# A two-block transformer kernel on one core: a later modulation step, regrouped branch splits, and a joint release of two PSUM pairs

## The chip, the cores and the metric

The kernel runs on 1 core of one Trainium2 chip. The metric is the device time of one execution in microseconds (us). Before the change the median of 3 runs is 1881.95 us (1880.67 to 1885.56). The core's engines appear under their short names: PE (matrix products, and PEld for its weight loads), DVE (vector work), ACT (activations and copies), POOL (here only small loads and fills), SP (issues the weight loads to the DMA engines).

## The reference

Two blocks run one after the other on a sequence of 256 tokens of width 1024, each with 2 layers. All three edits lie in the first block, whose layer is, cut to what matters:

```python
mod = (c_act @ w_ada + b_ada)[:, None, :]
sh1, sc1, g1, sh2, sc2, g2 = jnp.split(mod, 6, axis=-1)
h = rmsnorm(x, norm1_w) * (1 + sc1) + sh1
u = h @ w_in                       # 1024 x 5632: pool, conv, q, k, v, gates
...
gates = jax.nn.sigmoid(gate_logits).reshape(B, S, N_BRANCH, D)
merged = (gates[:, :, 0] * (y_pool @ p_pool)
          + gates[:, :, 1] * (y_conv @ p_conv)
          + gates[:, :, 2] * (y_attn @ p_attn))
x = x + g1 * (merged @ w_out)
h2 = rmsnorm(x, norm2_w) * (1 + sc2) + sh2
x = x + g2 * ((jax.nn.silu(h2 @ w_gate) * (h2 @ w_up)) @ w_down)
```

The feed-forward width is 2816. The second block (three kinds of attention, then 16 experts of which each token takes 2) is the same code before and after.

## The kernel before, in words

All weights are float32. A product is made exact enough by splitting each operand into a high and a low part: ACT copies a loaded tile `raw` into `whi` (a rounding copy), DVE subtracts to get `wlo`, and PE forms three matmuls for each pair of tiles: high by high, high by low, low by high.

The unit of work is a *step* `s`. In a layer of the first block the steps are numbered by constants: from `S_WIN` (the 22 steps of `w_in`, two for each 512 columns), `S_BR` (4 steps of the three branch projections), `S_OUT` (4 of `w_out`), `S_FF` (24 of gate and up: for each of 6 blocks of columns two steps of gate, then two of up), `S_DOWN` (the steps of `w_down`). One step is one load of about 1 MB by SP into one of 3 slots of `raw`, one `split` on ACT (whi), one `split` on DVE (wlo), and `product(s)` on PE: 24 matmuls. The other loads of the ring, `w_ada`, take turns with them where the table `AFTER` says so; DVE multiplies such a tile into `acc` right after its split (two instructions, `ada`). There are 3 buffers of whi and wlo (`SPLIT`), so ACT writes whi of step s+3 only after `product(s)`.

A *job* is one 512-column result. It fills a pair of PSUM banks, `gp[:, q % 2]` for job q: so there are two pairs, 0 and 1, which jobs use in turn. PE waits on `pair_free[q % 2]` before the first matmul of a job, and that count rises by 2 for each job once its result has been read.

Each engine runs its own list in the order of the code, and a wait holds everything behind it on that engine. No scheduler moves anything; the order around the change is written out by hand:

- **`take_mod(vec)`** on DVE reads the sums that PE made of `acc` (`sum_mod(vec)`) and adds the bias. For vec 3 it is one instruction on 128x8 elements. PE's `turn`s (16 transposes of the q and k columns, after `product(10)`) wait for `qk_ready` and for `mod_taken` to have counted this step, as they write the same PSUM bank.
- **The branch steps.** ACT makes six sigmoids of the gates (L872), with the copies of two transposed pieces (`bt_hi`, L785) and four splits among them. DVE reads each branch job with `merge(b, n)` (L1393, and an addition L1397 or L1399), which frees its PSUM pair. After the last merge PE transposes the second half of `merged`, ACT copies it (`xt_hi`), DVE makes the low part with `lows` (L1267), and only then does `product(S_OUT)` start.
- **Feed-forward.** Gate job q = `J_FF + 2j` is odd and lies in pair 1, the up job that follows in pair 0. ACT applies Silu to the gate pair into `sg` (L901) and then frees pair 1. DVE multiplies the up pair by `sg` into `ab` (L1507) and then frees pair 0. PE transposes `ab` (`turn_ab(j)`) after the two gate steps of the next block. The first job of `w_down` again lies in pair 1, its second in pair 0.

Of the kernel before, what the change touches and what calls it, by code (L numbers as in the profile page):

```python
# [59 lines left out]
S_BR = S_WIN + 2 * WIN_JOBS  # L60
S_OUT = S_BR + 4
# [173 lines left out]
def program(nc, A, out):  # L235
    with ExitStack() as top:
# [172 lines left out]
        pair_free = [counted(f"pair_free{p}", 2 * PAIR_USES[p], 2, 2 * PAIR2_USES[p]) for p in range(2)]  # L409
# [42 lines left out]
        silu_done = counted("silu_done", FF_BLOCKS)  # L452
# [304 lines left out]
        def _(act):  # L757
# [13 lines left out]
            for l in range(LAYERS):  # L771
                def split(s, l=l):
                    g = G_OF["split", s]
                    _, units, cols = weights(("split", s), l)

                    act.wait_ge(*landed[g % RAW].at(l, 16 * (g // RAW + 1)))

                    act.wait_ge(*w_used.at(l, s + 1 - SPLIT))
                    act.activation(slot(whi, s % SPLIT, units, cols), slot(raw, g % RAW, units, cols),  # L779
                                   ACT.Copy).then_inc(hi_done.sem, 1)  # L780
# [88 lines left out]
                for i in range(6):  # L869

                    act.wait_ge(*pair_free[(5 + i) % 2].at(l, 2 * ((5 + i) // 2) + 2))
                    act.activation(gl[:, :, COLS * i:COLS * (i + 1)], gl[:, :, COLS * i:COLS * (i + 1)], ACT.Sigmoid).then_inc(gates_ready.sem, 1)  # L872
                    if i == 1:
                        for b in range(2):
                            high_plain(2 + b, X_ATT + b, bt_hi[:, 4 + 2 * b:6 + 2 * b, :])
                    if i % 2:
                        split(S_BR + i // 2 + 2)
                split(S_OUT + 1)
                for b in range(4):
                    high_plain(b, X_MERGE + b, xt_hi[:, 2 * b:2 * b + 2, :])  # L880
                for s in range(S_OUT, S_FF):
# [6 lines left out]
                for s in range(S_FF, S_DOWN):  # L888
                    split(s + 2)
                    j, r = divmod(s - S_FF, 4)  # L890
                    wide = min(COLS, FF - COLS * j)
                    if r == 2:
                        if j >= 1:
                            for b in range(2):
                                high_plain(2 * ((j - 1) % 2) + b, X_ACT + 2 * (j - 1) + b, at_hi[:, 4 * (j - 1) + 2 * b:4 * (j - 1) + 2 * b + 2, :])

                            act.wait_ge(*ab_ready.at(l, j))
                        q = J_FF + 2 * j

                        act.wait_ge(*w_used.at(l, JOB_END[q] + 1))  # L900
                        act.activation(sg[:, :, 0:wide], gp[:, q % 2, :, 0:wide], ACT.Silu).then_inc(silu_done.sem, 1)  # L901
                        act.wait_ge(*silu_done.at(l, j + 1))
                        act.sem_inc(pair_free[q % 2].sem, 2)
                for s in range(S_DOWN, S_LAYER - 2):
                    split(s + 2)
                    if s == S_DOWN + 1:
# [11 lines left out]
            for l in range(LAYERS):  # L918
# [28 lines left out]
                for s in range(S2_UQ):  # L947
                    split(s + 2)
                    if s % 2:
                        j = s // 2  # L950
# [21 lines left out]
                for s in range(S2_UQ, S2_OUT):  # L972
                    split(s + 2)
                    q = J2_UQ + s - S2_UQ
# [4 lines left out]
                for i in range(AJ + 4):  # L979
# [5 lines left out]
                    j = i - 2  # L985
# [9 lines left out]
                    j = i - 3  # L995
# [87 lines left out]
        def _(dve):  # L1083
# [46 lines left out]
            for l in range(LAYERS):  # L1130
# [79 lines left out]
                def take_mod(vec, l=l):  # L1210

                    dve.wait_ge(*acc_read.at(l, vec + 1))
                    if vec in (2, 5):
                        i = vec // 3

                        dve.wait_ge(*grow_in.at(l, 32))
                        b = MOD_BANK[vec]
                        dve.tensor_tensor(grow[:, i, :], mp[:, b:b + 2, :].rearrange("p a n -> p (a n)"), grow[:, i, :], ALU.add).then_inc(mod_taken.sem, 1)
                    else:
                        src = gp[:, 0, vec, 0:KD] if l == 0 and vec < 2 else mp[:, MOD_BANK[vec], 0:KD]  # L1220
                        dve.tensor_tensor(modc[:, vec, :], src, pcol[:, l, KD * vec:KD * (vec + 1)], ALU.add).then_inc(mod_taken.sem, 1)
# [212 lines left out]
                    dve.wait_ge(params_in, PARAMS)  # L1434
                qkcur, poolcur = qkw[:, l, :, :], poolw[:, l, :, :]
                for s in range(10):
                    if s == 9:
                        take_mod(3)
                    split(s + 2)
                    if s % 2:  # L1440
                        take_w_in(s // 2)
                    if l == 0 and s == 0:
                        angles()
                    if l == 0 and s == 3:
                        rope()
                    if 5 <= s < 9:
                        qk_norm_rope(s - 5)
                    if s == 7:
                        take_mod(2)
# [3 lines left out]
                dve.tensor_tensor(cu, cu, u[:, :, 4 * COLS + 256:5 * COLS], ALU.mult).then_inc(cu_ready.sem, 1)  # L1453
                for i in range(12):
                    split(10 + i + 2)
                    if 0 <= i - 4 < HEADS:
                        take_o(i - 4)
                    if 0 <= i - 2 < HEADS:
                        soft_max(i - 2)
                    if i == 5:  # L1460
                        pool_windows()
                    if i == 7:
                        short_conv()
# [16 lines left out]
                low(X_CONV, bt_hi[:, 2:4, :], bt_lo[:, 2:4, :])  # L1480
                lows(X_ATT, 2, (bt_hi, bt_lo), 4, 2)
                for s in range(S_BR, S_OUT):
                    for q, _, _, _, _, _, _ in group_jobs(s):
                        merge((q - J_BR) // 2, (q - J_BR) % 2)
                    split(s + 2)
                lows(X_MERGE, 4, (xt_hi, xt_lo), 0)
                for s in range(S_OUT, S_FF):
                    split(s + 2)
# [5 lines left out]
                for s in range(S_FF, S_DOWN):  # L1494
                    split(s + 2)
                    j, r = divmod(s - S_FF, 4)
                    wide = min(COLS, FF - COLS * j)
                    if s == S_FF + 7:
                        take_mod(5)
                    if r == 2 and j >= 1:  # L1500
                        lows(X_ACT + 2 * (j - 1), 2, (at_hi, at_lo), 4 * (j - 1), 2 * ((j - 1) % 2))
                    if r == 3:
                        q = J_FF + 2 * j + 1

                        dve.wait_ge(*w_used.at(l, JOB_END[q] + 1))
                        dve.wait_ge(*silu_done.at(l, j + 1))
                        dve.tensor_tensor(ab[:, :, 0:wide], gp[:, q % 2, :, 0:wide], sg[:, :, 0:wide], ALU.mult).then_inc(ab_ready.sem, 1)  # L1507
                        dve.wait_ge(*ab_ready.at(l, j + 1))
                        dve.sem_inc(pair_free[q % 2].sem, 2)
                for s in range(S_DOWN, S_LAYER - 2):  # L1510
                    split(s + 2)
                    if s == S_DOWN + 1:
                        lows(X_ACT + 2 * (FF_BLOCKS - 1), 1, (at_hi, at_lo), FF_CHUNKS - 2, 2)
                    if s == S_DOWN + 5 and l < LAYERS - 1:
                        take_mod(0, l + 1)
                        take_mod(1, l + 1)
                        norm_columns(0, 0, l + 1)
# [55 lines left out]
            for l in range(LAYERS):  # L1573
# [35 lines left out]
                for s in range(S2_UQ):  # L1609
                    split2(s + 2, l)  # L1610
                    if s % 2:
                        j = s // 2
# [792 lines left out]
```

## Time and profile before

| | before |
|---|---|
| median of 3 runs | 1881.95 us |
| profiled execution | 1881.95 us |
| its span in the trace | 1880.2 us (1.75 us lie around it) |
| PE busy | 1619.5 us, 86% of the span |
| DVE busy | 943.0 us, 50% |
| ACT busy | 616.0 us, 33% |
| DMA | 427.65 MB, 227 GB/s over the span |
| first block | up to about 926 us of the span |

In a row of the timeline the first number is the start in us from the start of the span, the second the length; then engine, line of the kernel, operation, what is written and read, the tile's shape and the count. A bracket at the end gives how long the engine had been idle and what ended that. `[1.88 <-DVE u L1393]` says: idle 1.88 us, until DVE's instruction of line 1393 that writes `u` was done. Matmuls of PE overlap, so for them the distance between two starts counts, not the length: 0.227 us for a matmul of 512 columns at the full clock, and thus 5.44 us from one product of 24 to the next. PEclk is the granted clock as a share of full speed (2.4 GHz); it has two levels, 1 and 0.5 (1.2 GHz), and a number between them is a mean over a stretch.

### The profile page before, as it was taken

What the parts mean: (1) busy time and instruction counts of PE and PEld (TensorE: products, weight loads), DVE (VectorE), ACT (ScalarE), POOL (GpSimd) and SP (SyncE); (2) the same over time, 40 slices, a digit from 0 to 9 for tenths busy, and PEclk for the clock granted to TensorE, in tenths of its full rate; (3) what the DMA queues carried; (4) which work ended last, traced back from release to release, by engine and by line L of the source; (5) the groups of instructions that cost most, each with busy time, mean ns of one, the idle gap of its engine ahead of it and who ended that gap; (6) DMA issues with size and microseconds to landing.
All of it is one profiled execution on the core that took longest, in us unless ns stands there. A gap on an engine that the chain in (4) does not pass through costs nothing.

```text
span 1880.2 us, 19165 instructions
## 1 busy us (share of the span) xinstructions
PE 1619.5 (86%) x7639; PEld 1123.2 (60%) x7639; DVE 943.0 (50%) x1394; ACT 616.0 (33%) x871; POOL 29.5 (2%) x59
## 2 busy tenths in 40 slices
PE   2889879999699987999796967999969696899995
PEld 1677757788577766888585754333328575433331
DVE  5896667854587766554555653111135574211102
ACT  1335633442334444443243711111124371111111
POOL 2000000000000000000100000000000000000000
PEclk8999998999799988999897978999989797899998
DMA  9685346855587443655553065999965306599994
GB/s 331 228 284 183 134 157 224 310 182 179 176 294 264 140 134 121 230 177 189 173 173 123 1 225 194 387 386 386 387 250 183 123 1 245 194 387 386 386 387 184
DMA packets 199019, 427.65 MB, mean 227 GB/s; under 512 B 8056, under 2 KB 16432, under 8 KB 198928
## 3 DMA queue, kind: packets, MB, share of 16 engines
q1 hardware_dynamic: 195344, 417.43, 63.0%
q0 software_dynamic: 3360, 8.87, 1.7%
q8 instruction: 64, 1.05, 0.2%
q14 instruction: 27, 0.22, 0.0%
q10 hardware_dynamic: 224, 0.07, 0.0%
HBM read 425.30 MB, written 1.05 MB: 227 GB/s over the span
## 4 chain that ended last, share of the span: by engine, by line
PE 40%; SPq 13%; DVE 7%; DMA 2%; ACT 1%; issue 1%; DVEq 0%
SPq L680 13%; PE gp L1934 12%; PE gp L2106 8%; PE gp L2267 8%; PE gp L2252 2%; DMA raw_deep<-in_exp_w_down 2%; PE mp L2298 1%; PE mp L2125 1%; PE mp L2164 1%; PE mp L2175 1%; PE mp L2174 1%; PE mp L2183 1%; DVE stats L1547 1%; DVE x L1563 1%; PE mp L2196 0%
## 5 line engine op out<-in xcount | busy, mean ns | idle before, releaser
L1200 DVE TENSOR_TENSOR wlo<-raw,whi 128x2048 fp32r<-128x2048 f32 (+1 forms) x132 | 289.6, 2194 | 225.2 <-ACT whi L779 223.9
L779 ACT ACTIVATE whi<-raw 128x2048 fp32r<-128x2048 f32 (+1 forms) x132 | 242.1, 1835 | 370.5 <-PE gp L1934 207.2
L1934 PE MATMUL gp<-whi,xt_hi 128*128 128x512 f32 (+1 forms) x800 | 318.9, 399 | 31.6 <-DVE xt_lo L1249 14.1
L1934 PE MATMUL gp<-wlo,xt_hi 128*128 128x512 f32 (+1 forms) x800 | 312.8, 391 | 0.0
L1934 PE MATMUL gp<-whi,xt_lo 128*128 128x512 f32 (+1 forms) x800 | 312.4, 391 | 0.0
L1934 PEld LDWEIGHTS gp<-whi,xt_hi 128*128 128x128 f32 x800 | 155.5, 194 | 71.8 <-DVE wlo L1200 16.8
L1934 PEld LDWEIGHTS gp<-whi,xt_lo 128*128 128x128 f32 x800 | 155.3, 194 | 31.3
L1934 PEld LDWEIGHTS gp<-wlo,xt_hi 128*128 128x128 f32 x800 | 155.5, 194 | 29.3 <-issue 0.2
L1805 DVE TENSOR_SCALAR pr<-slots,key,dg 128x128 f32<-128x128 f32 x64 | 19.3, 344 | 261.0 <-PE gp L2288 261.0
L1110 DVE SCALAR_TENSOR_TENSOR acc<-raw,cact,acc 128x1024 f32<-128x1024 f32 x69 | 88.5, 1282 | 3.4 <-DMA raw<-in_w_ada 2.0
L1127 DVE TENSOR_TENSOR wlo<-raw,whi 128x2048 fp32r<-128x2048 f32 (+3 forms) x36 | 68.3, 1907 | 41.2 <-ACT whi L925 40.6
L1819 DVE TENSOR_TENSOR pr<-pr,gp 64x512 f32<-64x512 f32 x32 | 21.7, 679 | 125.5 <-ACT pr L1030 125.5
L2106 PE MATMUL gp<-whi,xt_hi 128*128 128x512 f32 (+1 forms) x224 | 84.3, 376 | 0.0
L2106 PE MATMUL gp<-wlo,xt_hi 128*128 128x512 f32 (+1 forms) x224 | 83.6, 373 | 0.0
L2106 PE MATMUL gp<-whi,xt_lo 128*128 128x512 f32 (+1 forms) x224 | 83.6, 373 | 0.0
L2252 PE MATMUL gp<-pr,x 128*128 128x256 f32 x256 | 65.7, 406 | 6.7 <-DVE pr L1797 6.7
L1024 ACT ACTIVATE cgc<-gp 128x256 f32<-128x256 f32 x32 | 12.3, 384 | 178.3 <-PE gp L2288 178.3
L2267 PE MATMUL gp<-raw_deep,pr 128*64 128x512 f32 x288 | 65.8, 598 | 4.6 <-DMA raw_deep<-in_exp_w_down 3.1
L925 ACT ACTIVATE whi<-raw 128x2048 fp32r<-128x2048 f32 (+3 forms) x36 | 57.7, 1604 | 36.5 <-PE gp L2106 31.0
L1934 PE MATMUL gp<-whi,at_hi 128*128 128x512 f32 x176 | 69.4, 394 | 0.0
L1934 PE MATMUL gp<-whi,at_lo 128*128 128x512 f32 x176 | 69.3, 394 | 0.0
L1934 PE MATMUL gp<-wlo,at_hi 128*128 128x512 f32 x176 | 69.3, 394 | 0.0
(379 smaller groups left out, 2436.9 us busy)
## 6 DMA issues: line engine op xcount, KB each, us to landing
raw<-in_w_in SPq DMA_DIRECT2D x60, 1024.0 KB, 5.7
raw<-in_w_ada SPq DMA_DIRECT2D x42, 1024.0 KB, 5.4
raw_deep<-in_exp_w_down SPq DMA_DIRECT2D x36, 1024.0 KB, 14.2
raw_deep<-in_exp_w_gate SPq DMA_DIRECT2D x30, 1024.0 KB, 14.2
raw_deep<-in_exp_w_up SPq DMA_DIRECT2D x30, 1024.0 KB, 14.3
raw<-in_w_gate SPq DMA_DIRECT2D x20, 1024.0 KB, 5.2
raw<-in_w_up SPq DMA_DIRECT2D x20, 1024.0 KB, 5.2
raw<-in_w_down SPq DMA_DIRECT2D x20, 1024.0 KB, 5.0
```

Of the source, the lines that this page charges most:

```text
L680: sp.dma_start(parts_of(part, units, cols), src.rearrange("(k p) n -> p k n", p=P)).then_inc(there.sem, 16)
L779: act.activation(slot(whi, s % SPLIT, units, cols), slot(raw, g % RAW, units, cols), ACT.Copy).then_inc(hi_done.sem, 1)
L925: act.activation(slot(whi, s % SPLIT, units, cols), parts_of(part, units, cols), ACT.Copy).then_inc(hi_done.sem, 1)
L1110: ins = dve.scalar_tensor_tensor(out=a, in0=w[:, k, :], scalar=c, in1=a, op0=ALU.mult, op1=ALU.add)
L1127: dve.tensor_tensor(slot(wlo, s % SPLIT, units, cols), parts_of(part, units, cols), slot(whi, s % SPLIT, units, cols).bitcast(F32), ALU.su ...
L1200: dve.tensor_tensor(slot(wlo, s % SPLIT, units, cols), slot(raw, g % RAW, units, cols), slot(whi, s % SPLIT, units, cols).bitcast(F32), AL ...
L1805: ins = dve.tensor_scalar(place[:, t, :], slots[:, :], key[:, t, e:e + 1], dg[:, t, e:e + 1], ALU.is_equal, ALU.mult)
L1819: dve.tensor_tensor(ax, gx, bank_gu[0:CAP, :], ALU.mult).then_inc(ax_ready.sem, 1)
L1934: mm = pe.matmul(gp[:, q % 2, t, 0:wide], a[:, chunk, ts], w[:, unit, c0:c0 + wide], start=first and n == 0 and m == 0, stop=last and n == ...
L2106: mm = pe.matmul(gp[:, q % 2, t, 0:cols], a[:, chunk0 + unit, ts], w[:, unit, :], start=first and unit == 0 and m == 0, stop=last and unit ...
L2252: mm = pe.matmul(bank[:, GROUP * CAP * k:GROUP * CAP * (k + 1)], x[:, t, P * c:P * (c + 1)], pick[:, t, :], start=t == 0, stop=t == 1)
L2267: mm = pe.matmul(bank[columns, :], a[:, chunk0 + c, column0:column0 + CAP], w[:, c, :], start=first and c == 0, stop=last and c == 3)
```

## The change

Three edits in the first block, none in the second.

1. DVE's `take_mod(3)` stood ahead of `split(11)`. It now stands behind `split(12)`.
2. In the branch steps ACT now makes all six sigmoids first and the four splits behind them. DVE now makes `split(s + 2)` ahead of the merges of step s, not behind them.
3. In the feed-forward steps ACT no longer frees pair 1 after Silu. DVE frees both pairs, after it has written `ab`.

```diff
@@ ACT, the branch steps
                     if i == 1:
                         for b in range(2):
                             high_plain(2 + b, X_ATT + b, bt_hi[:, 4 + 2 * b:6 + 2 * b, :])
-                    if i % 2:
-                        split(S_BR + i // 2 + 2)
-                split(S_OUT + 1)
+                for s in range(S_BR, S_OUT):
+                    split(s + 2)
@@ ACT, feed-forward
                         act.activation(sg[:, :, 0:wide], gp[:, q % 2, :, 0:wide], ACT.Silu).then_inc(silu_done.sem, 1)
-                        act.wait_ge(*silu_done.at(l, j + 1))
-                        act.sem_inc(pair_free[q % 2].sem, 2)
@@ DVE, the w_in steps
                 for s in range(10):
-                    if s == 9:
-                        take_mod(3)
                     split(s + 2)
@@
                 for i in range(12):
                     split(10 + i + 2)
+                    if i == 0:
+                        take_mod(3)
@@ DVE, the branch steps
                 for s in range(S_BR, S_OUT):
+                    split(s + 2)
                     for q, _, _, _, _, _, _ in group_jobs(s):
                         merge((q - J_BR) // 2, (q - J_BR) % 2)
-                    split(s + 2)
@@ DVE, feed-forward
                         dve.wait_ge(*ab_ready.at(l, j + 1))
                         dve.sem_inc(pair_free[q % 2].sem, 2)
+                        dve.sem_inc(pair_free[1 - q % 2].sem, 2)
```

No instruction with a duration is added or taken away on any engine; SP's list is the same. The line numbers of the changed kernel are lower by 1 to 3 from the first removed line on.

DVE in layer 0, around step 10. The `modc` row is `take_mod(3)`, a `wlo` row is a split, an `acc` row half an `ada`. Before:

```order
L1326 TENSOR_TENSOR u<-w,sc 128x2x16x16 [waits v_chain]
L1221 TENSOR_TENSOR modc<-mp,pcol 128x8 [waits acc_read]
L1200 TENSOR_TENSOR wlo<-raw,whi 128x2048 [waits hi_done]
L1110 SCALAR_TENSOR_TENSOR acc<-raw,cact,acc 128x1024 [waits landed0]
L1110 SCALAR_TENSOR_TENSOR acc<-raw,cact,acc 128x1024 [waits v_chain]
L1295 COPY u<-gp 128x512 [waits w_used,raw_read0]
L1453 TENSOR_TENSOR u<-u 128x2x256 [waits pair_free0]
L1200 TENSOR_TENSOR wlo<-raw,whi 128x2048 [waits hi_done]
L1110 SCALAR_TENSOR_TENSOR acc<-raw,cact,acc 128x1024 [waits landed2]
L1110 SCALAR_TENSOR_TENSOR acc<-raw,cact,acc 128x1024 [waits v_chain]
```

The same place of the changed kernel:

```order
L1323 TENSOR_TENSOR u<-w,sc 128x2x16x16 [waits v_chain]
L1197 TENSOR_TENSOR wlo<-raw,whi 128x2048 [waits hi_done]
L1107 SCALAR_TENSOR_TENSOR acc<-raw,cact,acc 128x1024 [waits landed0]
L1107 SCALAR_TENSOR_TENSOR acc<-raw,cact,acc 128x1024 [waits v_chain]
L1292 COPY u<-gp 128x512 [waits w_used,raw_read0]
L1448 TENSOR_TENSOR u<-u 128x2x256 [waits pair_free0]
L1197 TENSOR_TENSOR wlo<-raw,whi 128x2048 [waits hi_done]
L1107 SCALAR_TENSOR_TENSOR acc<-raw,cact,acc 128x1024 [waits landed2]
L1107 SCALAR_TENSOR_TENSOR acc<-raw,cact,acc 128x1024 [waits v_chain]
L1218 TENSOR_TENSOR modc<-mp,pcol 128x8 [waits raw_read2,acc_read]
```

The step moved behind two splits, four instructions on `acc`, a copy and a product. PE's list is the same before and after, and in it the transposes wait for this step:

```order
L1940 MATMUL mp<-ident,u 128x128 [waits mod_taken,qk_ready]
```

DVE in the branch steps of layer 0; the first two rows that write `u` from `gp` are `merge(0, 0)` and `merge(0, 1)`. Before:

```order
L1267 TENSOR_TENSOR bt_lo<-mp,bt_hi 128x512 [waits ft_hi] x2
L1393 TENSOR_TENSOR u<-gp,gl 128x2x512 [waits gates_ready,w_used]
L1393 TENSOR_TENSOR u<-gp,gl 128x2x512 [waits w_used,gates_ready,pair_free1]
L1200 TENSOR_TENSOR wlo<-raw,whi 128x2048 [waits hi_done,pair_free0]
L1393 TENSOR_TENSOR gl<-gp,gl 128x2x512 [waits gates_ready,w_used]
L1397 TENSOR_TENSOR u<-u,gl 128x2x512 [waits pair_free1]
```

And changed:

```order
L1264 TENSOR_TENSOR bt_lo<-mp,bt_hi 128x512 [waits ft_hi] x2
L1197 TENSOR_TENSOR wlo<-raw,whi 128x2048 [waits hi_done]
L1390 TENSOR_TENSOR u<-gp,gl 128x2x512 [waits gates_ready,w_used]
L1390 TENSOR_TENSOR u<-gp,gl 128x2x512 [waits w_used,gates_ready,pair_free1]
L1197 TENSOR_TENSOR wlo<-raw,whi 128x2048 [waits hi_done,pair_free0]
L1390 TENSOR_TENSOR gl<-gp,gl 128x2x512 [waits gates_ready,w_used]
```

The first split of the branch steps moved ahead of the first two merges. At the end of these steps the last split moved ahead of the last merge in the same way, away from its place between that merge and the four `lows`.

ACT at the same place; the `gl` rows are the sigmoids, the `whi` rows the splits. Before:

```order
L785 ACTIVATE bt_hi<-mp 128x512 [waits tr_done] x2
L779 ACTIVATE whi<-raw 128x2048 [waits w_used,landed0]
L872 ACTIVATE gl<-gl 128x2x512 [waits pair_free1]
L872 ACTIVATE gl<-gl 128x2x512 [waits pair_free0]
L779 ACTIVATE whi<-raw 128x2048 [waits w_used,landed1]
L872 ACTIVATE gl<-gl 128x2x512 [waits pair_free1]
```

And changed:

```order
L785 ACTIVATE bt_hi<-mp 128x512 [waits tr_done] x2
L872 ACTIVATE gl<-gl 128x2x512 [waits pair_free1]
L872 ACTIVATE gl<-gl 128x2x512 [waits pair_free0]
L872 ACTIVATE gl<-gl 128x2x512 [waits pair_free1]
L872 ACTIVATE gl<-gl 128x2x512 [waits pair_free0]
L779 ACTIVATE whi<-raw 128x2048 [waits w_used,landed0]
```

Four sigmoids moved ahead of the first split.

## Rows read from the trace of the kernel before

**Rows 1.** The page: the chain that ended last, by engine.

```profile
PE 40%; SPq 13%; DVE 7%; DMA 2%; ACT 1%; issue 1%; DVEq 0%
```

**Rows 2.** Busy by stretch (window, length, PE, PEld, DVE, ACT, POOL, PEclk, DMA).

```profile
290.00:420.00 130.00, 128.78 (x614) 107.31 (x613) 89.87 (x65) 54.37 (x42) 0.00 (x0) 0.98 0.73 251
```

**Rows 3.** Timeline (columns as above), DVE at and behind `take_mod(3)`, layer 0.

```profile
128.43 0.16 DVE L1221 TENSOR_TENSOR modc<-mp,pcol 128x8 f32<-128x8 f32 x1
...
136.88 2.60 DVE L1110 SCALAR_TENSOR_TENSOR acc<-raw,cact,acc 128x1024 f32<-128x1024 f32 x2
```

**Rows 4.** Timeline, PE: the transposes behind `product(10)`, layer 0.

```profile
130.86 1.91 PE L1942 MATMUL mp<-ident,u 128*128 128x128 f32 x16
```

**Rows 5.** Timeline, PE: 16 transposes after a long idle time, second block.

```profile
940.55 3.57 PE L2125 MATMUL mp<-ident,x 128*128 128x128 f32 x16 [14.18 <-DVE x L1563]
```

**Rows 6.** The chain in order of time (start, length): the products behind these transposes.

```profile
944.11 48.94 PE gp L2106 x240
```

**Rows 7.** Timeline, ACT in the branch steps, layer 0.

```profile
223.11 1.91 ACT L779 ACTIVATE whi<-raw 128x2048 fp32r<-128x2048 f32 x1
224.91 2.00 ACT L872 ACTIVATE gl<-gl 128x1024 f32<-128x1024 f32 x2
```

**Rows 8.** Timeline, DVE in the branch steps, layer 0.

```profile
223.97 2.53 DVE L1393 TENSOR_TENSOR u<-gp,gl 128x1024 f32<-128x1024 f32 x2
...
245.70 1.22 DVE L1399 TENSOR_TENSOR u<-u,gl 128x1024 f32<-128x1024 f32 x1
246.84 2.28 DVE L1200 TENSOR_TENSOR wlo<-raw,whi 128x2048 fp32r<-128x2048 f32 x1
249.05 2.48 DVE L1267 TENSOR_TENSOR xt_lo<-mp,xt_hi 128x512 fp32r<-128x512 f32 x4
```

**Rows 9.** Timeline, PE: idle times ahead of products and transposes, layer 0.

```profile
106.56 0.50 PE L1934 MATMUL gp<-whi,xt_hi 128*128 128x512 f32 x1 [3.49 <-DVE wlo L1200]
...
225.34 0.47 PE L1934 MATMUL gp<-whi,bt_hi 128*128 128x512 f32 x1 [1.88 <-DVE u L1393]
...
238.56 0.51 PE L1934 MATMUL gp<-whi,bt_hi 128*128 128x512 f32 x1 [0.35 <-DVE wlo L1200]
...
250.38 0.50 PE L1934 MATMUL gp<-whi,xt_hi 128*128 128x512 f32 x1 [2.31 <-DVE xt_lo L1267]
```

**Rows 10.** Stretches of one product each (window, length, PE, PEld, PEclk, DMA).

```profile
106.40:113.80 7.40, 7.24 (x24) 5.61 (x24) 0.77 0.81 283
225.20:231.00 5.80, 5.66 (x24) 4.43 (x24) 1.00 0.13 24
669.70:677.10 7.40, 7.28 (x24) 5.60 (x24) 0.77 0.35 109
696.40:704.50 8.10, 7.99 (x25) 6.42 (x26) 0.68 0.79 257
```

**Rows 11.** Timeline, PE: first matmuls of gate blocks 1, 2 and of w_down, layer 0.

```profile
314.12 0.39 PE L1934 MATMUL gp<-whi,xt_hi 128*128 128x512 f32 x1
...
338.51 0.39 PE L1934 MATMUL gp<-whi,xt_hi 128*128 128x512 f32 x1
...
420.75 0.40 PE L1934 MATMUL gp<-whi,at_hi 128*128 128x512 f32 x1
```

**Rows 12.** Timeline, DVE: `ab` of blocks 0, 1, 3, 5 in layer 0; block 0 in layer 1.

```profile
316.36 1.22 DVE L1507 TENSOR_TENSOR ab<-gp,sg 128x1024 f32<-128x1024 f32 x1
...
344.96 1.21 DVE L1507 TENSOR_TENSOR ab<-gp,sg 128x1024 f32<-128x1024 f32 x1
...
385.89 1.22 DVE L1507 TENSOR_TENSOR ab<-gp,sg 128x1024 f32<-128x1024 f32 x1 [1.14 <-PE gp L1934]
...
422.29 0.68 DVE L1507 TENSOR_TENSOR ab<-gp,sg 128x512 f32<-128x512 f32 x1
...
761.39 1.22 DVE L1507 TENSOR_TENSOR ab<-gp,sg 128x1024 f32<-128x1024 f32 x1
```

**Rows 13.** Timeline, SP: first load of the deeper expert buffers.

```profile
1100.98 0.67 SPq L680 DMA_DIRECT2D raw_more<-in_exp_w_up  x1
```

## The prediction, made before the changed kernel was timed

> **What bounds the kernel now.** I read the page first. Its chain gives PE 40% and SP's queue 13% [rows 1]; that is a mean over two blocks, and the edits lie in the first, so I went on to the busy times by stretch. In the feed-forward steps of layer 0 PE is busy 128.78 of 130 us while DVE has 89.87 and ACT 54.37 [rows 2]: PE sets the pace, and a product follows the last every 5.44 us. The steps of w_in and attention look the same. So a wait that PE gets moves everything behind it, and what DVE or ACT save is worth nothing until PE had been waiting for it. Then I read PE's list with its idle times around the edited places, and the rows of DVE and ACT beside them, to see how late each release would now be. All waits concerned are between PE, ACT and DVE; none of the moved work issues a DMA, and no load is late in these places because of PE.
>
> The sum is made against the profiled execution, whose time of 1881.95 us equals the median of the runs (span 1880.2, and 1.75 around it).
>
> **Edit 1, `take_mod(3)` behind `split(12)`.** The step costs 0.16 us and ran at 128.43, before PE had finished product(10); PE's transposes of q and k started at 130.86 without an idle time [rows 3, 4]. So the old place cost nothing there: its operand was ready and DVE was not held. In the new place it stands behind two splits, two ada pairs, the copy and the product. The rest of DVE's list does not wait for PE's transposes here, so its rows stay where they are, and the last of them starts at 136.88 and lasts 2.60 [rows 3]: the step now runs at 139.5. With 0.15 us to hand over (what lies elsewhere between the end of a DVE read and PE's next start) PE starts the transposes at 139.7, which is 8.8 us late. Queued behind them on PE is all the rest of the layer. ACT waits for these transposes too, for q and k, but has slack.
>
> After such an idle time PE is at the half level. 16 transposes took 1.91 us at full clock [rows 4] and 3.57 after an idle time of 14.18 [rows 5]: 1.7 more. The 240 matmuls behind those transposes took 48.94 us, 0.20 each, so the clock was at its full level when they began [rows 6]. Here too the product follows the transposes at once, so I price it at the full level. That makes 8.8 + 1.7 = 10.5 a layer, 21.0 for the two. Below: 17.6, if the transposes lose nothing. Above: the product takes as long as the slowest in the rows, 8.1 in place of 5.7 [rows 10], 25.8.
>
> The Trainium skill, TensorE: Matmul & The Clock Gate, Part 4 (PE-mode transpose), says that a transpose does not count as work for the clock in the way a matmul does, and that the full clock does not engage for it. By that rule the product behind the transposes would still start at 1.2 GHz, and the sum would be 2.4 a layer higher. The trace disagrees: 240 matmuls at 0.20 directly behind 16 transposes.
>
> **Edit 2, the branch steps.** ACT made the first split at 223.11, length 1.91, then two sigmoids in 2.00 [rows 7], and later two more. Now these four come first. Starts overlap by 0.1, so the split starts 3.8 late, at 226.9, and ends at 228.8. On DVE the low part of it now stands ahead of merge(0,0), which ran at 223.97 [rows 8]. It can only start at 228.85 and takes 2.3, the merge follows at 231.1 and takes 1.25, and it is the merge that frees the PSUM pair of the next product. PE started that one at 225.34, waiting for this very merge [rows 9]. It now starts at 232.45: 7.1 late.
>
> Against this stand two gains. The next low part but one is ready earlier, so the wait of 0.35 at 238.56 goes [rows 9]. And the split that stood between the last merge (245.70 to 246.92) and the four lows (249.05) is now done before that merge [rows 8], so the lows and product(S_OUT) come 2.1 earlier; the latter waited 2.31 for them [rows 9]. What is late next is the transposes of the same merge, which end about when the first two lows do. Net 7.1 - 0.35 - 2.1 = 4.65 a layer, 9.3 in all.
>
> The clock: the product at 225.34 had PEclk 1.00, its twin in layer 1 at 669.83 had 0.77 [rows 10]. Behind an idle time of 9 us both begin at half level; between the 7.4 and 8.1 of the rows I take 8.0, which is 2.3 more in layer 0 and 0.6 in layer 1. At product(S_OUT) the reverse: it now follows transposes at once, as in edit 1, and loses the half level that cost 2.3 in layer 1 (8.10 at 0.68) and, by the rows at 0.77, 1.6 in layer 0 [rows 10]. Sum 9.3 + 2.9 - 3.9 = 8.3. Below 5.4 (no new half level), above 12.2 (none of it given back).
>
> **Edit 3, pair 1 held until `ab`.** The gate step of block j+1 needs pair 1, and now waits for ab(j), which itself needs the last matmul of the up step. With nothing queued ahead of it, ab starts when PE's product is done and takes 1.22, as the one at 385.89, ahead of which DVE was idle 1.14 [rows 12]. Then DVE waits for its own end and passes two counts: 0.15, since DVE's next instruction starts that long after. With 0.1 to PE and what the last matmul overlaps, PE loses 1.65 per block. ACT's saved wait is worth nothing, as its next split waits for a load or for PE.
>
> Layer 1: in block 0, ab starts at 761.39 [rows 12], as PE begins the next step: 1.55. Blocks 1 to 4: 1.65 each. Block 5: a product of narrow matmuls is so short that DVE is still at a split (layer 0: ab at 422.29 to 422.97, where PE had begun w_down at 420.75 [rows 11, 12]): 2.5, with the hand-over. Sum 10.65, and 0.1 for each restart, 11.3.
>
> Layer 0 is worse, because DVE also has ada to do and stands behind loads. ab(0) runs 316.36 to 317.58, where gate(1) began at 314.12 [rows 11, 12]: 3.7. ab(1) runs 344.96 to 346.17, where gate(2) began at 338.51: the two waits together 7.9, since DVE's place there is set by loads, not by PE. After 3.49 idle a product took 7.4 at 0.77 [rows 9, 10], so both waits are followed by half level, 1.7 each. The first is swallowed by the second wait but for 0.9, because DVE then sees its split later. Blocks 2 to 4: 1.65 each; block 5: 2.5; and PE's old waits of 1.2 us in all for late splits in blocks 2 and 3 go. 7.9 + 0.9 + 1.7 + 5.0 + 2.5 - 1.2 = 16.8. Both layers 28. Below 24 (no half level); above 43, if each of nine short waits brings it.
>
> **The sum.** 21.0 + 8.3 + 28 = 57 us later, on 1881.95: 1939 us. Ends of all bounds together: 47 and 81, 1929 to 1963.
>
> **Rivals.**
> 1. *Absorbed by the expert loads (not slower).* Place: the second block's expert stage, where SP's queue stands in the chain with 13% [rows 1]. If its loads were issued at their old times while PE is late, the end would stay: all 57 returned, 1882. It decides at the first load of the deeper buffers, now at 1100.98 [rows 13]. Against: that load waits in the code for the attention's result (`oa_ready`), which is late with PE; and the three raw slots before it are freed by splits. 2 in 100.
> 2. *Every short wait brings the half level.* For: 0.77 at 669.83, where PE had been idle only 1.84. Against: 1.00 at 225.34 after 1.88 [rows 9, 10], and in edit 3 eleven microseconds of dense matmuls lie ahead of each wait. Nine times 1.7: 1954. 13 in 100.
> 3. *Waits as priced, but no clock cost.* For: only that the levels vary between twins. Minus 3.4, 2.9 and 2.6, and the gain at S_OUT kept: 1930. 12 in 100.
> 4. *Transposes do not lift the clock.* Then the products behind them in edits 1 and 2 stay slow: 4.8 more, and 3.9 not returned: 1948. What speaks against is [rows 6]: the full level at once. 6 in 100.
>    This is what the rule of the Trainium skill named under edit 1 would do.
> 5. *Edit 1 is hidden*, because something else holds the transposes' start anyway or the step runs earlier than its neighbours let it: 1918. Nothing in DVE's rows leaves room for it. 3 in 100.
>
> **Numbers.** My forecast has 64 in 100. A measurement of this kernel tells about 0.3% (5.6 us) from no change. Slower by more than that holds in all cases but the first: 0.97; within it 0.02; faster 0.01. Range for 8 in 10: 1925 to 1957, which takes in rivals 2 to 4 and both sides of the unknown clock costs.
>
> **What would show it.** PE idle about 8.6 us ahead of the 16 transposes behind product(10), released by DVE's modc, followed by transposes of 3.6 us; PE idle about 9 us ahead of the second branch product; product(S_OUT) right behind its transposes; 12 new waits for `ab`, ten of about 1.7 to 2.5 and two of 3.4 to 4 in layer 0. Wrong it would be if DVE's rows around step 12 moved, if PEclk fell in the short waits, or if the second block were shorter than before.

## The result, and the profile after

The changed kernel takes 1939.86 us (median of 4 runs, 1937.12 to 1943.25); the kernel before, run beside it, 1883.76. The ratio is 1.029, interval 1.0265 to 1.0316: 55 to 56 us slower, and 1939 us had been forecast. The profiled execution took 1939.04 us, its span is 1937.2, against 1880.2 before. So the two traces differ by 57.0.

The first block ends where PE makes 16 transposes for the second. That is at 940.55 in the trace before [rows 5] and at 998.33 in the one after: all of the difference, 57.8, lies in the first block. First the page of the changed kernel, its chain by engine:

```profile
PE 38%; SPq 13%; DVE 7%; ACT 2%; issue 2%; DMA 2%; DVEq 0%; ACTq 0%
```

This looks as before [rows 1], and SP's share is still 13%. The first load of the deeper expert buffers is what decides whether the loads took up the delay:

```profile
1158.75 0.43 SPq L680 DMA_DIRECT2D raw_more<-in_exp_w_up  x1
```

It was at 1100.98 [rows 13], so it too is 57.8 later, and the loads took up nothing. Now what PE waited for, the rows that are new or have grown (engine and line, what was waited for, us in total, times, the longest):

```profile
PE gp L1932 <- DVEq L1507: 26.1, 12, 5.2
PE gp L1932 <- DVE u L1390: 17.9, 2, 8.9
PE mp L1940 <- DVE modc L1218: 17.7, 2, 8.9
```

The first is edit 3: 12 waits, one for each block of two layers, ended by the release that DVE's sequencer passes (L1507 is the line added). The second is edit 2: the second branch product waits 8.95 for `merge(0, 0)`, where it waited 1.88 [rows 9]. The third is edit 1: it has no counterpart before, as these transposes had no idle time [rows 4]. Sum 61.7, of which 3.7 (the second row of waits) was there before.

The single waits in the timeline of PE, layer 0, then the first and the last of layer 1:

```profile
139.31 1.09 PE L1940 MATMUL mp<-ident,u 128*128 128x128 f32 x4 [8.83 <-DVE modc L1218]
242.10 0.76 PE L1932 MATMUL gp<-whi,bt_hi 128*128 128x512 f32 x1 [8.95 <-DVE u L1390]
332.91 0.76 PE L1932 MATMUL gp<-whi,xt_hi 128*128 128x512 f32 x1 [5.17 <-DVEq L1507]
362.50 0.47 PE L1932 MATMUL gp<-whi,xt_hi 128*128 128x512 f32 x1 [3.57 <-DVEq L1507]
388.59 0.47 PE L1932 MATMUL gp<-whi,xt_hi 128*128 128x512 f32 x1 [1.56 <-DVEq L1507]
452.60 0.47 PE L1932 MATMUL gp<-whi,at_hi 128*128 128x512 f32 x1 [2.37 <-DVEq L1507]
807.14 0.47 PE L1932 MATMUL gp<-whi,xt_hi 128*128 128x512 f32 x1 [1.71 <-DVEq L1507]
921.92 0.47 PE L1932 MATMUL gp<-whi,at_hi 128*128 128x512 f32 x1 [2.37 <-DVEq L1507]
```

The row 1.56 stands for the ordinary block: ab takes 1.22 and the hand-over the rest. Next the busy times of feed-forward in layer 0. The stretch holds the same 614 matmuls as [rows 2] and has its columns:

```profile
304.40:449.30 144.90, 131.47 (x614) 108.63 (x613) 90.22 (x65) 54.43 (x42) 0.00 (x0) 0.96 0.66 225
```

PE is busy 131.47 of 144.90 us, where it was busy 128.78 of 130. DVE's work has not grown (90.22 for 89.87); it is PE that stands.

The timeline of DVE in the branch steps of layer 0, which answers to [rows 8]:

```profile
238.53 2.29 DVE L1197 TENSOR_TENSOR wlo<-raw,whi 128x2048 fp32r<-128x2048 f32 x1 [4.77 <-ACT whi L779]
240.74 2.53 DVE L1390 TENSOR_TENSOR u<-gp,gl 128x1024 f32<-128x1024 f32 x2
...
264.14 1.22 DVE L1396 TENSOR_TENSOR u<-u,gl 128x1024 f32<-128x1024 f32 x1
265.29 1.28 DVE L1264 TENSOR_TENSOR xt_lo<-mp,xt_hi 128x512 fp32r<-128x512 f32 x2
```

DVE idles 4.77 for ACT's high part, then makes the split, and only then the merge that PE is waiting for. At the end of these steps the lows follow the last merge at once (265.29, against a split in between before): this is the part that gains.

### The profile page after: what moved, and what is told of

Read it like the earlier page. It is cut to its first block, busy times and chain, and to the rows that moved or that the text cites. A ratio compares the mean times of both kernels' runs of the same rounds, so it can differ in the third digit from the quotient of the medians.

```text
span 1937.2 us, 19165 instructions
## 1 busy us (share of the span) xinstructions
PE 1631.6 (84%) x7639; PEld 1132.3 (58%) x7639; DVE 944.8 (49%) x1394; ACT 616.9 (32%) x871; POOL 29.5 (2%) x59
## 4 chain that ended last, share of the span: by engine, by line
PE 38%; SPq 13%; DVE 7%; ACT 2%; issue 2%; DMA 2%; DVEq 0%; ACTq 0%
SPq L680 13%; PE gp L1932 10%; PE gp L2104 8%; PE gp L2265 8%; PE gp L2250 2%; DMA raw_deep<-in_exp_w_down 1%; PE mp L2296 1%; PE mp L2123 1%; PE mp L2162 1%; PE mp L2173 1%; PE mp L2172 1%; PE mp L2181 1%; DVE stats L1545 1%; DVE x L1561 1%; PE mp L2194 0%
```

## The experiments

Times are medians against the kernel before on the same chip (1881.63 us beside the first four, 1879.68 beside the other four).

### Edit 1 alone

```diff
-                    if s == 9:
-                        take_mod(3)
...
                     split(10 + i + 2)
+                    if i == 0:
+                        take_mod(3)
```

> Edit 1 alone, take_mod(3) behind split(12); all else as before. Theory (each edit costs what it makes PE wait, plus the half level that follows): by the profile of the changed kernel the stretch from product(10) to the end of its two sets of transposes grows by 11.5 us a layer, and the attention steps behind it shrink by 1.3 and 1.9: +20, so 1903. Rival (waits only, clock costs nothing): +14, 1897. Rival (the attention steps did not shrink because of this edit): +23, 1906. In the profile PE idle about 8.8 ahead of the 16 transposes, released by modc.

Measured: 1896.07, ratio 1.0074 (1.0048 to 1.01), 9 to 19 us and in the middle 14. By time this fits the rival without a clock cost better than my 20, so the time does not decide. The profile does. What PE waited for at the transposes:

```profile
PE mp L1942 <- DVE modc L1221: 18.2, 2, 9.4
```

And the timeline of PE there, layer 0:

```profile
138.58 3.65 PE L1942 MATMUL mp<-ident,u 128*128 128x128 f32 x16 [8.84 <-DVE modc L1221]
...
141.88 0.78 PE L1934 MATMUL gp<-whi,xt_hi 128*128 128x512 f32 x1
```

The transposes took 3.65 in place of 1.91, so the half level did cost. From the start of product(10) to the start of the branch steps, layer 0 took 103.2 us against 94.0 before, layer 1 104.6 against 93.9: +20 in all, the expected sum. The span grew by 15.0 only. Some other places were shorter in this execution, which was luckier with the clock there: the second branch product of layer 1 took 5.7, not 7.3 us, product(S_OUT) there 7.3, not 8.1, and feed-forward and w_down of layer 0 together were 2.3 shorter. Those places have nothing to do with the edit, and their sizes differ between profiles in which nothing near them was changed; I can't say what share of the gap between 14 and 20 is such luck.

A second reason is the trace that I compared with. The same stretch, from product(10) to the branch steps, took 94.7 to 96.2 us in both layers of all six other profiles without edit 1 (the experiments below, all but the one of half the distance); the trace before, with 94.0 and 93.9, is the shortest of the seven. Against the middle of the six (95.4 and 95.0) edit 1 alone costs 17.5, not 20.

One thing does belong to the edit. In the attention steps PE waits for ACT at one or both of two points in every profile without the edit. Here are those of edit 3 alone:

```profile
PE mp L1982 <- ACT sc L860: 2.8, 2, 1.9
PE mp L1991 <- ACT pt L866: 2.7, 2, 1.4
```

In the profile of edit 1 alone, in that of its half distance, and in that of the changed kernel, neither row is there. My reading is that DVE and ACT go ahead while PE stands at the transposes, and PE no longer has to wait for them later. The rows that are gone amount to 1.5 us a layer in the trace before and some 2.7 in that of edit 3 alone.

### Half the distance of edit 1

```diff
-                    if s == 9:
-                        take_mod(3)
...
+                    if i == 0:
+                        take_mod(3)
                     split(10 + i + 2)
```

> Half the distance of edit 1: take_mod(3) ahead of split(12), behind split(11), its ada, the copy and the product. Theory (PE waits until the step's own place in DVE's list): it runs 4.8 us earlier than with edit 1, at 134.7 in layer 0, so PE idles 4.0 us a layer; transposes at the half level for part of them, +0.8 to +1.7, the product behind them +0 to 1: 4.0 + 1.7 + 0.5 a layer, less 1 to 3 in the attention steps: +9 to +12. Rival (any move behind split(11) costs the full 20): +20. Rival (a stall this short is made up in the attention steps): 0 to +4.

Measured: 1886.99, ratio 1.0047 (1.0031 to 1.0064): 6 to 12 us. PE's waits, then its timeline in layer 0:

```profile
PE mp L1942 <- DVE modc L1221: 9.1, 2, 5.1
```

```profile
135.65 1.73 PE L1942 MATMUL mp<-ident,u 128*128 128x128 f32 x7 [3.95 <-DVE modc L1221]
```

The wait is about half as long (3.95 in layer 0, where 4.0 was expected, and 5.13 in layer 1), and the price about half. It is the step's own place in DVE's list that sets the wait, not the fact that it was moved. Both rivals fall.

### Edit 2 alone

```diff
-                    if i % 2:
-                        split(S_BR + i // 2 + 2)
-                split(S_OUT + 1)
+                for s in range(S_BR, S_OUT):
+                    split(s + 2)
...
                 for s in range(S_BR, S_OUT):
+                    split(s + 2)
                     for q, _, _, _, _, _, _ in group_jobs(s):
                         merge((q - J_BR) // 2, (q - J_BR) % 2)
-                    split(s + 2)
```

> Edit 2 alone, both its halves. Theory: 7.1 late at the second branch product, 2.1 and 0.35 gained, clock +2.3 and +0.6 there and -1.6 and -2.3 at product(S_OUT): +8, so 1891. Rival (no gain at S_OUT, the idle time alone): +14 to +17, 1897 to 1900. In the profile PE idle 8.95 ahead of the second branch product in both layers.

Measured: 1890.15, ratio 1.0045 (1.0029 to 1.0062): 5 to 12 us, where 8 was expected. The idle time alone would be 14 or more, so the gain at product(S_OUT) is real, and the rival without it falls.

The wait ahead of the second branch product (two layers, 17.9 in all), and then two stretches:

```profile
PE gp L1933 <- DVE u L1392: 17.9, 2, 9.0
```

```profile
258.40:263.80 5.40, 5.40 (x24) 4.47 (x25) 3.58 (x3) 2.26 (x2) 0.00 (x0) 1.00 0.00 0
712.40:717.80 5.40, 5.40 (x24) 4.47 (x25) 3.56 (x3) 2.24 (x2) 0.00 (x0) 1.00 0.00 2
```

The two stretches are product(S_OUT) of layers 0 and 1 (window, length, busy of PE, PEld, DVE, ACT, POOL, PEclk, DMA): the clock is full in both, where it was 0.68 in layer 1 before [rows 10].

### Its two halves, each by itself

ACT's half:

```diff
-                    if i % 2:
-                        split(S_BR + i // 2 + 2)
-                split(S_OUT + 1)
+                for s in range(S_BR, S_OUT):
+                    split(s + 2)
```

> ACT's half of edit 2 alone: six sigmoids, then four splits; DVE's merges still ahead of its splits. Theory (the two halves cost only together): the high part of the first split is done 3.8 us later, but DVE is at the merges until then and PE needs the low part only for the product after the next: 0, within 2 us of before. Rival (ACT's late splits cost by themselves): +7 a layer or a good part of it, +5 to +14.

Measured: 1882.42, ratio 1.001 (0.9994 to 1.0027). PE's wait ahead of the second branch product is unchanged:

```profile
226.62 0.47 PE L1933 MATMUL gp<-whi,bt_hi 128*128 128x512 f32 x1 [1.86 <-DVE u L1392]
```

DVE's half:

```diff
                 for s in range(S_BR, S_OUT):
+                    split(s + 2)
                     for q, _, _, _, _, _, _ in group_jobs(s):
                         merge((q - J_BR) // 2, (q - J_BR) % 2)
-                    split(s + 2)
```

> DVE's half of edit 2 alone: each split ahead of the merges of its step; ACT's order as before. Theory: the first low part can start at 225.05 in layer 0 in place of 226.54, so merge(0,0) comes 3.3 us late rather than 7.1; 2.1 and 0.35 gained; net +0.85 a layer; clock: the idle time of 5.2 us brings the half level in layer 0 (+1.7 to +2.3) and product(S_OUT) keeps the full one (-1.6 and -2.3): +1.7 + 2 - 3.9 = 0, within 2.5 us of before. Rival (the price is that of DVE's order, whatever ACT does): +8, as both halves together.

Measured: 1882.20, ratio 1.0013 (0.9998 to 1.0029).

```profile
230.10 0.77 PE L1934 MATMUL gp<-whi,bt_hi 128*128 128x512 f32 x1 [5.16 <-DVE u L1393]
```

The wait is 5.16, which is 3.3 more than 1.88 as worked out, and the gain behind it makes up for it. By the medians each half costs 2.5 to 2.7 us, which the noise does not tell from nothing, and both together 8.5. The intervals (up to 5.1 and 5.5 us) do not exclude that the two prices simply add up; the traces do. The wait ahead of the second branch product is 1.86 with ACT's half, 5.16 with DVE's, and 8.95 with both, where the two effects added would make 5.2. And the stretch from the first branch product to the second of w_out, both layers together, takes 79.7 to 82.4 us in the five profiles without edit 2 (82.1 in the trace before), 80.8 with ACT's half, 82.4 with DVE's, and 89.9 with both. The late high part of ACT matters only if DVE stands behind it with a merge still to do, and DVE's order costs little if the high part is early. The rival of DVE's half (+8) falls; that of ACT's half is excluded down to its lowest end (+5).

### Edit 3 alone

```diff
 ACT
-                        act.wait_ge(*silu_done.at(l, j + 1))
-                        act.sem_inc(pair_free[q % 2].sem, 2)
 DVE
                         dve.sem_inc(pair_free[q % 2].sem, 2)
+                        dve.sem_inc(pair_free[1 - q % 2].sem, 2)
```

> Edit 3 alone. Theory: layer 0 +17, layer 1 +11, and a later fall of the clock at the first w_down steps of +1.6 each: 28 to 31, so 1911 to 1914. Rival (the 12 idle times alone, 26 us less the 1 to 2 that PE waited before, no clock): +24, 1907. Sum check: the three edits alone should add up to the +56 of all three; if a later edit is partly paid by an earlier one, their sum is larger by the part that is shared.

Measured: 1916.24, ratio 1.0181 (1.0156 to 1.0205): 29 to 39 us, the middle 34, a little over the 28 to 31 expected and well over the rival's 24. PE's waits for the release, then the first two in the timeline:

```profile
PE gp L1933 <- DVEq L1508: 26.0, 12, 3.8
```

```profile
318.21 0.47 PE L1933 MATMUL gp<-whi,xt_hi 128*128 128x512 f32 x1 [3.82 <-DVEq L1508]
348.03 0.77 PE L1933 MATMUL gp<-whi,xt_hi 128*128 128x512 f32 x1 [3.57 <-DVEq L1508]
```

The idle times are 26.0 in sum. From the first gate product to the first of w_down layer 0 grew by 18.7 and layer 1 by 12.5; from there to the next stage each grew by 1.7 more, which is the half level at a product of w_down. That makes 34.6; what is not idle time is clock, some 8 us (1.2 of waits before are gone, and twelve restarts cost 0.1 each).

Of these 8 us the 1.7 in layer 0 is not shown to belong to the edit. It lies at the product behind `sum_mod`, and the same stretch of w_down is as long in the profiles of edit 2 alone and of its ACT half (79.4 us; 79.5 here, 77.8 before), which leave feed-forward as it was. The 1.7 in layer 1 does belong to it: the first product of w_down, which follows the wait of 2.37, takes 7.2 us up to the start of the next product here and in the changed kernel, and 5.5 in all eight others, also in the one below, where that wait is 1.03.

The sum check: 14.4 + 8.5 + 34.6 = 57.5 for the three alone, and 56 for all three. They add up within the noise, which is 3 to 5 us for each edit: no edit is seen to pay for another.

### Edit 3 with `ab` ahead of DVE's split

```diff
 DVE, fourth step of each block
-                    split(s + 2)
-                    if s == S_FF + 7:
-                        take_mod(5)
 ...
                     if r == 3:
                         ...
                         dve.sem_inc(pair_free[q % 2].sem, 2)
+                        dve.sem_inc(pair_free[1 - q % 2].sem, 2)
+                    split(s + 2)
+                    if s == S_FF + 7:
+                        take_mod(5)
```

ACT's release is taken away as in edit 3. The edit moves one thing more than the heading says: in block 1 `take_mod(5)` (1.23 us on DVE), which stood behind the split, now comes after `ab` too.

> Edit 3 with ab (and its two releases) ahead of DVE's split in the fourth step of each block. Theory (the longer waits of blocks 0, 1 of layer 0 and of block 5 come from what DVE has queued ahead of ab): all 12 idle times fall to about 1.6 us. Layer 1: 5 x 1.6 + 0.9 + restarts = 9.5; layer 0: 9.5 plus what DVE's splits and ada, now 1.4 later per block, add: 10 to 14. In all +20 to +24 against +28 to +31 of edit 3 alone. Rival (in layer 0 the loads and ada set DVE's pace whatever the order): layer 0 stays at +17 in all and the whole at +27.

Measured: 1904.53, ratio 1.0139 (1.0122 to 1.0156): 23 to 29 us, 8 to 10 less than edit 3 alone. The time does not exclude the rival's +27; the trace does.

```profile
318.14 0.47 PE L1933 MATMUL gp<-whi,xt_hi 128*128 128x512 f32 x1 [1.56 <-DVEq L1503]
345.55 0.74 PE L1933 MATMUL gp<-whi,xt_hi 128*128 128x512 f32 x1 [2.75 <-DVEq L1503]
...
436.83 0.47 PE L1933 MATMUL gp<-whi,at_hi 128*128 128x512 f32 x1 [1.03 <-DVEq L1503]
```

The wait of block 0 fell from 3.82 to 1.56, that of block 5 from 2.37 to 1.03: they did come from what DVE had queued ahead of ab. Block 1 fell only to 2.75, with `take_mod(5)` out of the way as well, and block 2 is at 2.50, so there the expectation of 1.6 for all twelve was wrong; DVE was still at the lows of the block before (ab started at 344.04 and at 371.11, right behind them). Layer 0 came to +13.9, where the rival had +17, and layer 1 to +10.2, over the same stretch before. What is left of a full block when nothing is queued ahead of `ab` is the 1.56.

### A version that gains: only the later splits ahead of the merges

```diff
                 for s in range(S_BR, S_OUT):
+                    if s > S_BR:
+                        split(s + 2)
                     for q, _, _, _, _, _, _ in group_jobs(s):
                         merge((q - J_BR) // 2, (q - J_BR) % 2)
-                    split(s + 2)
+                    if s == S_BR:
+                        split(s + 2)
```

> The kernel before with only the part of edit 2 that gains: on DVE the splits of the last three branch steps stand ahead of their merges, the first stays behind; ACT's order as before. Theory: 2.1 and 0.35 a layer less waiting and product(S_OUT) at the full clock (1.6 and 2.3): -8.7, so 1874, ratio 0.995. Rival (the split ahead of the last merge delays that merge, as it may not be ready): between -2 and +2. Rival (time gained but clock still falls at product(S_OUT)): -4.8, ratio 0.9975.

Measured: 1874.95 against 1881.63, ratio 0.9956 (0.9938 to 0.9974): faster than both kernels, by 5 to 12 us. The interval holds my theory (0.995) and ends just short of the rival with the slower clock (0.9975). The profile shows which of its parts came true (first the stretches of product(S_OUT) in both layers, with the columns of before; then the timeline of PE and that of DVE in layer 0):

```profile
249.60:255.00 5.40, 5.38 (x17) 4.29 (x18) 3.58 (x3) 2.40 (x3) 0.00 (x0) 0.68 0.01 5
693.70:699.20 5.50, 5.44 (x17) 4.33 (x18) 3.59 (x4) 2.44 (x3) 0.00 (x0) 0.69 0.03 10
```

```profile
248.43 1.09 PE L1945 MATMUL mp<-ident,u 128*128 128x128 f32 x8 [1.76 <-DVE u L1399]
249.62 0.50 PE L1937 MATMUL gp<-whi,xt_hi 128*128 128x512 f32 x1
```

```profile
247.14 1.23 DVE L1399 TENSOR_TENSOR u<-u,gl 128x1024 f32<-128x1024 f32 x1
248.29 1.28 DVE L1267 TENSOR_TENSOR xt_lo<-mp,xt_hi 128x512 fp32r<-128x512 f32 x2
```

The product starts right behind its transposes: the 2.31 of idle time [rows 9] is gone, and so is the wait of 0.35. But PEclk is 0.68 and 0.69. The part of the gain that was to come from the clock did not come in this execution, the slowest of the seven (1877.10), and it was expected for the wrong reason: following its transposes at once does not by itself give a product the full level. The waits and their restarts make 5.7: the stretch from the first branch product to the second of w_out takes 36.9 and 37.0 us, and 39.8 in both layers of edit 3 alone. The measured middle is 7 to 8; what lies between I can't assign.

## Why the prediction was right, point by point

**PE sets the pace, so its waits reach the end.** Right: 57.8 of added time at the end of the first block, 57.0 at the end of the kernel. The second block is 0.8 shorter, which the prediction had named as a sign of being wrong, and that is all that was given back. The rival in which the expert loads absorb the delay fell, and so did the one that hides edit 1. Of the others, the half level behind every short wait (1954) falls by the time and by nine of the ten short waits, no clock cost (1930) by the transposes of 3.65, and transposes that do not lift the clock (1948) by the time and by the products behind them, 6.7 and 6.5 where it needed 8.1.

**Edit 1.** The wait: 8.8 forecast, 8.83 and 8.85 in the trace. The transposes: 1.7 more, as 3.65 in place of 1.91. The product behind them was priced at the full level, and that missed: it took 6.7 and 6.5 us, not 5.7. The first matmuls of this product in the changed kernel, layer 0:

```profile
142.61 0.78 PE L1932 MATMUL gp<-whi,xt_hi 128*128 128x512 f32 x1
143.18 0.63 PE L1932 MATMUL gp<-wlo,xt_hi 128*128 128x512 f32 x1
143.61 0.63 PE L1932 MATMUL gp<-whi,xt_lo 128*128 128x512 f32 x1
```

and the stretches of the product in layers 0 and 1 (window, length, PE, PEld, PEclk, DMA):

```profile
142.60:149.10 6.50, 6.49 (x24) 5.16 (x24) 0.84 0.16 61
620.90:627.30 6.40, 6.32 (x24) 5.04 (x24) 0.87 0.15 56
```

Two starts lie 0.43 apart, twice the distance at full clock: the product begins at the half level, and by 0.84 and 0.87 it has the full one for most of its length. In all six cases of the three kernels in which these transposes start late, the product behind them took 6.5 to 6.9 us. Stretch by stretch edit 1 came to 11.6 and 11.4 a layer instead of 10.5. The rule of the Trainium skill, TensorE: Matmul & The Clock Gate, Part 4 (PE-mode transpose), by which transposes do not count as work for the clock in the same way, would have made it 8.1. The trace lies between: the level rose earlier than that rule gives and later than I took it. In the second block it was full from the second matmul behind the transposes on (the first three start at 1001.71, 1002.05 and 1002.28), as before [rows 6]; the 0.20 that the prediction took from there is a mean over matmuls of 512 and of 164 columns, those of 512 follow each other by 0.23.

**What was left out.** I had the attention steps unchanged. They shrank by 1.3 and 1.9 us in the changed kernel, as I read it because DVE and ACT use PE's stop to get ahead. From the transposes' end to the branch steps the three kernels with edit 1 or half of it took 76.2 to 77.1 us, the seven without it 78.2 to 81.7.

**The size of edit 1.** Alone it was measured at 9 to 19 us, the middle 14, and 21.0 had been forecast: the term was too large. The stretch from product(10) to the branch steps gives 20.0 against the trace before, with the attention steps' share taken off, and 17.5 against the middle of the six other profiles; what is left down to 14 lies within the interval.

**Edit 2.** The second branch product came 7.1 late (idle 8.95 against 1.88), as forecast; it took 8.07 and 8.27 where I had 8.0. product(S_OUT) came right behind its transposes and at the full clock in both layers of the changed kernel. That it has the full clock I had put down to its following transposes at once. This reason failed: the version with the later splits alone has the same transposes and the same start, and 0.68 and 0.69. The 3.9 us of this term came out right, but not for the cause given, and which cause it is stays open. From the first branch product to the second of w_out: +4.9 in layer 0 and +2.8 in layer 1, forecast 5.35 and 2.95.

**Edit 3.** The ordinary wait is 1.56 where 1.65 had been taken, the last one of a layer 2.37 for 2.5, the second 3.57 for 3.4 to 4. The first one was mis-sized: 5.17, not 3.7. I took PE's place as that of the trace before, but the first gate product ran 1.2 faster this time (7.36 against 8.53 us), and DVE, which stands behind loads, did not: PE came to the wait earlier and left it at the same time. Over the stage this cancels: layer 0 +17.2 (16.8 forecast), layer 1 +10.7 (11.3 forecast). After the wait at w_down the product took 7.34 in layer 1 (5.6 before), and in layer 0 the half level came one step later, behind `sum_mod`, at 8.36 (7.35 before). I had priced no clock there: 1.7 is missing from the sum in layer 1, where it follows the wait of 2.37:

```profile
921.90:929.20 7.30, 7.28 (x25) 5.85 (x26) 2.25 (x1) 0.00 (x0) 0.00 (x0) 0.77 0.84 288
```

So PEclk did fall behind one of the ten short waits, which the prediction had named as a sign of being wrong. The products right behind the nine others show no fall (5.5 to 5.6 us, and 2.9 for the narrow ones). The 1.7 of layer 0 is not shown to come from the edit, as kernels without it have it too. Alone edit 3 was measured at 29 to 39 us, the middle 34, and 28 had been forecast: this term was too small.

**Why the sum is so near.** Measured by stretches of the two traces, edit 1 is 1.9 over the forecast, edit 2 and edit 3 together 1 below, the clock at w_down 3.4 over, and the attention steps 3.2 below. These misses are of 1 to 3 us each and cancel. By the medians of the edits alone they are larger: 14.4, 8.5 and 34.6 against 21.0, 8.3 and 28. Edit 1 was forecast 6.6 too high and edit 3 6.6 too low, and that this cancels is luck; the 1939 is nearer than the working deserves. The range of 1925 to 1957 had room for either miss.

## What to carry to other kernels

Two PSUM pairs are worth two only while each is freed by its own reader. If the release of the first waits for the reader of the second, the next product waits for a whole read (1.56 us a block here, and more where the reading engine has other work queued), however little work it moves.

A step that takes 0.16 us has the price of its place: what counts is who waits for it, and how much stands ahead of it in its engine's list. Before moving a step, ask for each engine in turn whether the one that waits for it is the one that sets the pace; and test the halves of an edit that touches two engines apart, as here either half cost 3 us or less and both together 8.5.

## What the runs showed of the hardware that was not expected

Product(S_OUT) follows the same pieces in four kernels: 8 transposes, 1.76 us of idle time, 8 transposes, then the product. Its clock was full in all six cases of the three kernels in which PE had stopped for 5 to 9 us some 25 us earlier (the changed one, edit 2 alone, DVE's half of it), and at the half level for part of it in both cases of the version without that stop (0.68 and 0.69). So behind the same short pause the product had the full level or not, and what differed was the stop well before it. Whether that stop is the cause is not settled; no run was made that changes the distance alone. A price for the half level at a given place is therefore good to 1.6 or 2.3 us, and not better.

The part that PE idles between the end of `ab` on DVE and its own next start is 0.30, when DVE first waits for its own instruction and then passes the count by its sequencer. The row of `ab` that belongs to the wait of 1.56 at 388.59:

```profile
387.07 1.23 DVE L1504 TENSOR_TENSOR ab<-gp,sg 128x1024 f32<-128x1024 f32 x1 [0.65 <-PE gp L1932]
```

Where the instruction itself carries the count it is 0.15 here: `take_mod(3)` runs at 139.00 for 0.17, and PE's transposes start at 139.31.
